# Four token mixers on one core: where the filling matmuls stand in two recurrences

## What was changed

In each of the four levels l = 1 to 4 of branch A's inverse, the piece between the first small product and the second goes behind the second, where two pieces then follow one another. In branch B the piece between the two halves of the scores goes behind the scores, where five pieces then stand. The number and the order of the pieces stay the same.

```diff
                     blocks32(lambda h, q, b, o, at: mm(bank[5][q, o], m13(h)[q, b], Td[q, h, :], start=True, stop=True,
                                                        tile_position=at)).then_inc(s_a_v_done, 1)
-                    fill(1)
+                    fill(0)
                     pe.wait_ge(s_a_v_ready, 5 * i + l)
                     blocks32(lambda h, q, b, o, at: mm(bank[6][q, o], v_lev[q, h, :], Ud[q, h, :], start=True, stop=True,
                                                        tile_position=at)).then_inc(s_a_dx_done, 1)
-                    fill(1)
+                    fill(2)
...
                 for j in range(2):
                     if j == 1:
-                        fill(1)
+                        fill(0)
                     for l in range(NLOW):
...
                 last.then_inc(s_b_scores_done, 1)
-                fill(4)
+                fill(5)
                 pe.wait_ge(s_b_p_ready, 10 * i + 10)
```

## The computation

```python
mod = cond @ w_mod[l] + b_mod[l]
shift, scale, gate = jnp.split(mod, 3, -1)
hn = _rmsnorm(h, norm_g[l]) * (1.0 + scale[:, None, :]) + shift[:, None, :]
u = hn @ w_in[l]
...
# branch A, token by token
sa = jnp.einsum('bhvk,bhk->bhv', S, -kk_t)
S = (S * w_t[:, :, None, :] + sa[..., None] * (kk_t * a_t)[:, :, None, :]
     + v_t[..., None] * k_t[:, :, None, :])
...
# branch B, chunk by chunk
scores = jnp.sum(q_c[:, :, :, None, :] * k_c[:, :, None, :, :] * jnp.exp(rel), -1)
o = (jnp.einsum('bhts,bhsv->bhtv', scores, v_c)
     + jnp.einsum('bhtk,bhkv->bhtv', q_c * jnp.exp(b), S))
...
merged = sum(merge_gates[:, :, b_i] * (branches[b_i] @ w_branch[l, b_i]) for b_i in range(N_BRANCH))
h = h + gate[:, None, :] * (merged @ w_out[l])
```

## Where the time went without the edit

| | |
|---|---|
| median of 3 runs | 1123.6 us (1122.23 to 1123.87) |
| the profiled execution | 1122.39 us, span 1120.2 us |
| busy PE | 1080.2 us, 96% of the span |
| busy PEld | 845.1 us, 75% |
| busy DVE, ACT, POOL | 590.4, 319.9, 376.7 us |
| mean granted TensorE clock | 0.985 |
| chain that ended last | PE 89%, DVE 6%, POOL 2% |
| idle of DVE before L1890, on PE L906 | 38.2 us in 32 waits |
| idle of DVE before L1903, on PE L910 | 39.9 us in 24 waits |
| idle of PE on issue before L1050, 755 to 905 us | 3.5 us in 5 waits |

### Its profile

The page is one execution under the profiler, slowest core; times in us unless marked ns, Lnnn a source line. Parts: engine busy times, 40 slices in busy tenths (PEclk is TensorE's granted clock), DMA queues, the critical chain, the costliest instruction groups (busy, mean ns, idle before and its releaser), DMA issues.

```text
span 1120.2 us, 23135 instructions
## 1 busy us (share of the span) xinstructions
PE 1080.2 (96%) x10052; PEld 845.1 (75%) x10052; DVE 590.4 (53%) x1045; ACT 319.9 (29%) x533; POOL 376.7 (34%) x343
## 2 busy tenths in 40 slices
PE   5999999989999999999999999999999999999997
PEld 5976788757677777777777787777777777887885
DVE  3368953885346423333433316746777576424543
ACT  4175102421421221221221134135444341001321
POOL 2231543321326621221221233335434339663000
PEclk8889999999999999999999999999999999999999
DMA  9600111210101101101101121111111116412221
GB/s 355 250 1 19 47 48 47 75 29 24 34 26 40 34 26 40 35 25 40 35 26 35 30 67 37 38 52 41 34 41 35 40 41 255 150 39 94 85 85 56
DMA packets 80132, 70.27 MB, mean 63 GB/s; under 512 B 4128, under 2 KB 68896, under 8 KB 80032
## 3 DMA queue, kind: packets, MB, share of 16 engines
q1 hardware_dynamic: 74560, 49.34, 14.1%
q10 hardware_dynamic: 5472, 19.47, 4.8%
HBM read 64.60 MB, written 4.19 MB: 61 GB/s over the span
## 4 chain that ended last, share of the span: by engine, by line
PE 89%; DVE 6%; POOL 2%; ACT 1%; issue 1%; DMA 1%; SPq 0%; ACTq 0%; DVEq 0%; POOLq 0%
PE bank L582 52%; PE bank L1095 8%; PE bank L631 8%; PE bank L682 3%; PE bank L1050 1%; DVE slots L1664 1%; DVE slots L1757 1%; PE bank L906 1%; PE bank L910 1%; PE bank L658 1%; PE bank L788 1%; PE bank L689 1%; PE bank L852 1%; PE bank L649 1%; PE bank L875 1%
## 5 line engine op out<-in xcount | busy, mean ns | idle before, releaser
L582 PE MATMUL bank<-hn_hi,w_hi 128*128 128x512 f32 x880 | 362.4, 412 | 6.3 <-ACT slots L1207 2.3
L582 PE MATMUL bank<-hn_lo,w_hi 128*128 128x512 f32 x880 | 344.1, 391 | 0.0
L582 PE MATMUL bank<-hn_hi,w_lo 128*128 128x512 f32 x880 | 343.4, 390 | 0.0
L497 POOL CAST w_hi<-w_raw 128x512 fp32r<-128x512 f32 x110 | 87.6, 796 | 560.7 <-PE bank L582 560.7
L582 PEld LDWEIGHTS bank<-hn_hi,w_hi 128*128 128x128 f32 x880 | 165.0, 188 | 48.2 <-issue 7.4
L582 PEld LDWEIGHTS bank<-hn_hi,w_lo 128*128 128x128 f32 x880 | 165.4, 188 | 36.3
L582 PEld LDWEIGHTS bank<-hn_lo,w_hi 128*128 128x128 f32 x880 | 165.4, 188 | 31.7 <-issue 1.9
L499 POOL TENSOR_TENSOR w_lo<-w_raw,w_hi 128x512 fp32r<-128x512 f32 x110 | 155.8, 1417 | 8.8
L1229 ACT ACTIVATE stage<-bank 128x512 f32<-128x512 f32 x64 | 37.2, 598 | 161.2 <-PE bank L582 144.2
L1816 DVE TENSOR_TENSOR stage<-stage,bank 128x512 f32<-128x512 f32 x48 | 33.0, 687 | 52.6 <-PE bank L631 51.4
L1207 ACT ACTIVATE slots<-bank 128x512 f32<-128x512 f32 x42 | 24.6, 598 | 123.0 <-PE bank L582 122.9
(11 more groups left out here) (322 smaller groups left out, 1627.7 us busy)
## 6 DMA issues: line engine op xcount, KB each, us to landing
w_raw<-in_w_in SPq DMA_DIRECT2D x110, 256.0 KB, 2.8
slots<-in_w_mod SPq DMA_DIRECT2D x16, 512.0 KB, 11.2
slots<-in_x SPq DMA_DIRECT2D x8, 512.0 KB, 9.5
w_branch<-in_w_branch SPq DMA_DIRECT2D x32, 128.0 KB, 2.7
slots<-in_w_mod ACTq DMA_DIRECT2D x8, 512.0 KB, 5.0
slots<-in_w_out ACTq DMA_DIRECT2D x8, 512.0 KB, 6.3
xr<-in_x ACTq DMA_DIRECT2D x8, 512.0 KB, 3.6
out<-xr ACTq DMA_DIRECT2D x8, 512.0 KB, 2.6
```

Of the source, the lines that this page charges most:

```text
L497: nc.gpsimd.tensor_copy(w_hi[p][:, :, :], w_raw[p][:, :, :]).then_inc(s_w_hi_ready, 1)
L582: last = mm(o, w[p][:, k4, :], h[:, k, n * HALF:(n + 1) * HALF], start=(p == 0 and k4 == 0 and q == 0), stop=(p == 1 and k4 == 3 and q == 2))
```

## Timing with the edit

Slower: a run takes 1.9% more time than it did.

The changed kernel takes 1.0194 times the time of before (95% interval 1.0175 to 1.0213): 1142.21, 1143.25 and 1148.79 us against a median of 1122.92 us. A fourth run took 2113.4 us, for a reason that no trace here shows, and is left out of the ratio. By the ratio the loss is 21.8 us where 9.9 us was forecast, so the time lies above the range that ends at 1138 us.

What follows compares the result with a forecast made beforehand. TensorE was taken to set the end, through the time from one of its instructions to the next. 1123.6 + 11.5 (branch A) - 1.6 (branch B) = 1133.5 us, range 1129 to 1138.

Steps and rivals of the forecast that it cites:

- +11.5 us in branch A: Branch A's inverse: 4 levels in 8 blocks, each 0.36 us longer as TensorE waits for VectorE's masked copy, 32 x 0.36.
- -1.6 us in branch B: Branch B's scores: the middle piece moved behind them makes four pieces five, saving 8 x 0.20 us; no wait disappears.
- a level grows from 3.94 us to 4.30 us: Branch A, each level: 0.90 + about 0.05 + 0.39 + 1.58 + 1.38 = 4.30 us, 0.36 us more.
- a second piece behind the second product buys nothing but a join: Branch A: one piece already covered the second product's reply; a piece behind another costs 1.38 us, saving 0.20 us.
- The 0.05 us that the sum allowed for the signal from VectorE: Branch A, each level: about 0.05 us for the signal, added to the 0.90 us until VectorE's masked copy ends.
- waits for nothing where it stands: Branch B, middle piece between the halves of the scores: it has no wait there, so moving it earns just 8 x 0.20 us.
- eight joins of 0.20 us: Branch B, one per block: a piece behind another saves 0.20 us of changing between kinds of matmul, -1.6 us in all.
- short pauses: Both branch stretches: TensorE's only long waits are short pauses of issue, so the time between its instruction starts counts; no size given.

## Afterwards

### Why the prediction was wrong

The direction was right, the size was half of what came. Forecast was +9.9 us as +11.5 us in branch A and -1.6 us in branch B; measured was +21.8 us by the ratio, and in the traces +12.3 us in branch A and +8.5 us in branch B. The loss has two main causes: TensorE now waits for VectorE in branch A, which was forecast, and it waits for its own instructions in branch B, 8.2 us more than before, which was not.

**Branch A: right.** The step was that TensorE has nothing to do while VectorE masks the first small product, that a level grows from 3.94 us to 4.30 us, and that a second piece behind the second product buys nothing but a join. The level measured 4.31 us, with 0.49 us in it in which TensorE waits for VectorE's copy; the join (two pieces side by side) earned 0.18 us and the reply cost 0.55 us. The 0.05 us that the sum allowed for the signal from VectorE came from no row of the kernel before; it measured 0.04 us. With branch A's part of the change alone the kernel took 1.0111 times the time of before, 12.5 us more, and branch A's stretch 12.0 us more.

**Branch B: wrong, and this is the step that failed.** The prediction said of the piece between the two halves of the scores that it "waits for nothing where it stands" and that moving it is worth eight joins of 0.20 us. It took the piece's own waits for all that matters, and put the pauses of issue in the half behind it (idle time in which the profile shows nothing that TensorE waits for) at nothing. The piece did a service that no semaphore shows: it broke a row of short instructions that TensorE uses up faster than they are brought. Without it, the scores of a block are one row of 188 matmuls and 188 weight loads in 1.74 us, and in five of the eight blocks TensorE stands still in it for 2.3 us on average and 2.6 us at most. The five pauses grew from 3.5 us to 11.7 us. Around each of them, 256 records (matmuls and weight loads) take 3.6 to 3.7 us on average in both kernels; of this the records themselves fill 2.8 us with the piece among them and 1.1 us without it. With branch B's part of the change alone the kernel took 1.012 times the time of before, 13.5 us more, with pauses of 12.9 us. With 32 tiny matmuls added at the start, which are 128 records more, three pauses left their blocks and came up in three that had had none. Counted from the first record of TensorE, each pause stood again ahead of one whose number leaves 193 when it is divided by 256; a cause in the blocks' own work can't do that. And each pause ended 2.2 to 3.0 us after the start of a packet of 16 KiB, some 256 instructions, in the queue that brings TensorE its instructions.

The rows were there to see it: the waits of TensorE before, in branch B, held five pauses of issue of 3.5 us in the scores, up to 1.2 us long, in the half behind the piece that was to go. The prediction named them short pauses and put no price on what would come if the piece ahead of them went.

**The clock.** The prediction had no term for it. In the changed kernel the granted clock falls to half (1.2 GHz) for 3.4 us each behind two of the long pauses, which costs 3.1 us; with branch B's part alone it is at half for 13.7 us of branch B, which costs 5.6 us. In the three traces with long pauses the clock fell at some of them; in the two traces without (the kernel before, and branch A's part alone) it was 1.00 over the whole of branch B. Between the branches it fell for 3.4 us behind a wait of 1.8 us in the traces of the two parts alone, and not behind the same wait in the others. So the clock's part changes from execution to execution: the slowest of the three counted runs, 1148.79 us, had a mean granted clock of 0.976, the other two 0.982. That the pause is what lowers the clock was not tried by itself, and why it falls behind some idle times and not behind others stays open.

**The joins.** Moving the piece behind the scores was put at 0.20 us a block, for one change less between kinds of matmul. Without the pauses and the clock it is worth 0.36 us (1.75 us less in the scores, 1.39 us more behind them in the second block), -2.9 us instead of -1.6 us. That size was off too, but toward a smaller loss.

The sum of the changed kernel's trace: branch A +12.3 us; branch B +8.2 us of pauses, +3.1 us of clock and -2.9 us of joins, 8.4 us, against +8.5 us measured. The two parts alone cost 12.5 us and 13.5 us, more than 21.8 us together. In the traces the parts' spans add up to 7.1 us more than the whole's (13.1 + 13.8 - 19.8), and most of it is the clock: 2.5 us more in branch B and 1.6 us between the branches in either part. The rest was not taken apart.

### What to carry to other kernels

A piece of long work between two rows of short instructions has two uses: it hides a reply, which the chain of waits shows, and it gives TensorE's instructions time to come, which only pauses of issue show. Before such a piece is moved, look in the profile for idle time put down to issue in the short row behind it, and price the row without it: here 256 records around a pause took 3.6 to 3.7 us on average, and the piece of 1.6 us, taken out, came back as 1.6 us more of pause, on average, in each of the five blocks that pause. Two pieces in one place are worth their join only if the other place has no reply to wait for: here 0.18 us was earned and 0.55 us paid in every level.

### What the runs showed of the hardware that was not expected

- TensorE's instructions came in packets of 16 KiB, one for about 256 records (79 packets, 1.29 MB; with 128 records more 80 packets, 1.31 MB). A row in which 256 records start in 1.1 us outran them. In the traces of five kernels (before, after and three variants) all 25 pauses ended 2.24 to 2.99 us after the start of a packet; where the packet had started 3.01 us or more ahead, there was none. The Trainium skill says in "Runtime: NRT & Kernel Launch", section "Instruction fetch mechanics", that instructions are refilled in blocks of 16 KiB, 256 instructions; the packets here and the pauses, all at multiples of 256 records from one another, agree. The same section says that the fetching is hidden because instructions are issued more slowly than they are fetched; here it isn't hidden: 11.7 us of pauses in the changed kernel, and 3.5 us already before.
- Which blocks pause depends here on the count of instructions from the start of the kernel: 32 tiny matmuls over 700 us earlier moved the pauses from blocks 1, 3 and 6 to blocks 2, 5 and 7.
